# The last group's gates inside the Fourier stage, and three weight blocks loaded behind it

## What was changed

The order of steps: the last group (m = 7) leaves its `ga`, `u` and `mix` out of the main list, and `steps_2` puts one of these twelve behind each of the first twelve Fourier steps (now called F1, F2, F3). The four channel groups get a syb buffer each, and there are three TT buffers in place of two. The gate tiles of m = 7 use PSUM banks 6 and 7, the first Fourier steps the double banks 8 to 10. `win` and `winc` are one buffer for each block. Two blocks of `winc` are loaded at `wcl` as before, and three behind the stores of the Fourier results. The gates of channel groups 0 and 1 are read back at the first Fourier step, and the x tiles 2 to 5 of layer 1 after the last.

```diff
-            for h in range(4):
+            for h in range(4 if m < 7 else 0):
...
-        for part, lo, hi in ((gates, 25, 31), (part1, 40, 130), (part2, 141, 199), (part3, 199, 202), (part4, 232, 246)):
+        for part, lo, hi in ((gates, 25, 31), (part1, 40, 130), (part2, 141, 199), (part3, 199, 202), (part4, 226, 236)):
...
     def steps_2():
-        out = [("S1", (0, i)) for i in range(4)]
+        four = [("F1", (0, i)) for i in range(4)]
         for g in range(5):
             for i in range(4):
-                out += [("S1", (g + 1, i))] if g < 3 else []
-                out += ([("S2", (g - 1, i))] if g > 0 else []) + ([("M2", (g, i))] if g < 4 else [])
+                four += [("F1", (g + 1, i))] if g < 3 else []
+                four += ([("F3", (g - 1, i))] if g > 0 else []) + ([("F2", (g, i))] if g < 4 else [])
+        gates = []
+        for h in range(4):
+            gates += [("ga", (7, h)), ("u", (7, h))] + ([("mix", (7, h - 1))] if h else [])
+        gates.append(("mix", (7, 3)))
+        out = []
+        for i, s_ in enumerate(four):
+            out += [s_] + gates[i:i + 1]
         return out
...
-    S1, S2 = steps_1(), steps_2()
+    S1 = steps_1() + steps_2()
...
# pe
-            z, n = take(key)
+            z, n = take(key, (6, 7), 1) if key[1] == 7 and key[0] in ("ga", "u") else take(key)
...
+                z, n = take((w, g, i), (8, 9, 10) if (w, g) in (("F1", 0), ("F1", 1), ("F2", 0)) else (8, 9, 10, 11), 2)
...
# act
+            if (w, k) == ("Vc", 0):
+                e.wait_ge(*C.at("consl", 1))
+                e.activation(out=esink[:], in_=esink[:], func=AF.Exp).then_inc(*C.done("esx", 0))
+                e.wait_ge(*C.at("syl", 2))
+                e.wait_ge(*C.at("syl", 3))
...
# pool
             elif w == "wcl":
...
-                for blk in (2, 0, 1, 3, 4):
-                    e.dma_start(out=ap(winc, blk * 4096, [[1, 4096]]), in_=d_win1.ap()[:, blk * 4096:(blk + 1) * 4096]
-                                ).then_inc(*C.landed("wlc", blk, blk))
+                for blk in (2, 0):
+                    winc_load(blk)
...
         for g in range(3):
             for i in range(4):
-                e.wait_ge(*P.emptied(("S2", g, i)))
...
+                e.wait_ge(*P.emptied(("F3", g, i)))
+            e.tensor_copy(out=yh[:, g, :], in_=syb[g][:, 0:256]).then_inc(*C.done("yh", g))
+            if g < 2:
+                e.wait_ge(*C.at("yh", g))
+                e.wait_ge(*C.at("syl", g))
+                winc_load((1, 3)[g])
+            if g == 1:
+                winc_load(4)
...
# sp
+            if (w, k) == ("F1", (0, 0)):
+                for j in range(29, 32):
+                    e.wait_ge(*C.at("sts", j))
...
+                for g in range(2):
+                    e.dma_start(out=syb[g][:], in_=d_sgb.ap()[:, g, :]).then_inc(*C.landed("sgl", g, g))
...
+            if (w, k) == ("gb", (7, 1)):
-            if (w, k) == ("gb", (7, 3)):
                 for j in range(29, 32):
                     e.wait_ge(*C.at("stx", j))
                 e.wait_ge(*P.filled(("turn", 7, 3)))
...
+        for g in (2, 3):
+            e.dma_start(out=syb[g][:], in_=d_sgb.ap()[:, g, :]).then_inc(*C.landed("sgl", g, g))
+        for i in range(4):
+            e.wait_ge(*P.filled(("F2", 0, i)))
+        x1_load(0)
+        x1_load(1)
+        for g in range(4):
+            for i in range(4):
+                e.wait_ge(*P.emptied(("F3", g, i)))
+            if g < 3:
+                e.dma_start(out=d_yT.ap()[:, 4 + g, :], in_=syb[g][:]).then_inc(*C.landed("syl", g, g))
+        e.dma_start(out=d_yT.ap()[:, 7, 0:512], in_=syb[3][:, 0:512]).then_inc(*C.landed("sye", 0, 0))
...
+        x1_load(2)
+        x1_load(3)
+        for g in range(3):
+            e.wait_ge(*C.at("syl", g))
+        e.wait_ge(*C.at("sye", 0))
+        e.dma_start(out=yTg[1][:], in_=d_yT.ap()[:, :, 256:512]).then_inc(*C.landed("yl", 2, 1))
+        e.dma_start(out=d_yT.ap()[:, 7, 512:S], in_=syb[3][:, 512:S]).then_inc(*C.landed("syl", 3, 3))
+        x1_load(4)
+        x1_load(5)
```

More of the change, by code:

```diff
@@ L222, in build @@
     ek = M.sub(40960)
+    late_at = ek.at + 16384
+    M.sub(128)
     rk = M.sub(M.end - M.at - 64)
-    win = wk.again().t("win", [128, 5, 8, 512], BF16)
+    a = wk.again()
+    win = {blk: a.t("win%d" % blk, [128, 8, 512], BF16) for blk in (3, 1, 4, 2, 0)}
     a = wk.again()
     GT = [a.t("GT%d" % g, [128, 32, 128], BF16) for g in range(4)]
-    syb = [a.t("syb0", [128, S], BF16)]
+    a = Map(nc, late_at, 24704)
+    syb = [a.t("syb%d" % i, [128, S], BF16) for i in range(2)]
+    TT = [None, a.t("TT1", [128, 32, 130], BF16)]
     a = ek.again()
@@ L246, in build @@
     mod1, gx1 = a.t("mod1", [128, 3 * D]), a.t("gx1", [128, D])
-    winc = ek.again().t("winc", [128, 5, 8, 512], BF16)
+    a = ek.again()
+    winc = {blk: a.t("winc%d" % blk, [128, 8, 512], BF16) for blk in (2, 0, 1, 3, 4)}
     r = rk.again()
@@ L265, in build @@
     ya = [r.t("ya%d" % i, [128, 512], BF16) for i in range(3)]
+    ya_end = r.at
     sgo = [r.t("sgo%d" % i, [128, 512], BF16) for i in range(3)]
@@ L279, in build @@
     XR.append(r1.again().t("XR3", [128, 8, 512], BF16))
[L280 to L283, removed]
+    TT[0] = Map(nc, ya_end, 8352).t("TT0", [128, 32, 130], BF16)
+    b = Map(nc, r1.at + 8192, ya_end - r1.at - 8192)
+    TT.append(b.t("TT2", [128, 32, 130], BF16))
+    syb += [b.t("syb%d" % i, [128, S], BF16) for i in (2, 3)]
+    yh = b.t("yh", [128, 4, 256], BF16)
     b = Map(nc, stg_at, 8192)
@@ L460, in stage_of @@
         return awst_[l][slot_of(l, cb) % len(awst_[l])]
+    TT_OF = (0, 1, 0, 2)
     BLOCKS = (("c", 0), ("c", 1), ("w", -1), ("w", 0), ("w", 1))
@@ L491, in pe @@
         ring = [0, 0, 0]
+        user = [None] * 8
         def take(key, banks=(0, 1, 2, 3, 4, 5), which=0):
@@ L495, in take @@
             ring[which] += 1
+            for half in ((z,) if z < 8 else (2 * z - 16, 2 * z - 15)):
+                if user[half] and user[half][1] != z:
+                    e.wait_ge(*P.emptied(user[half][0]))
+                user[half] = (key, z)
             return z, n
@@ L530, in proj @@
             for k in range(8):
-                i = e.matmul(out=P.f[z][:], lhsT=h[:, k, h0:h0 + 128], rhs=w[:, blk, k, :], start=k == 0, stop=k == 7)
+                i = e.matmul(out=P.f[z][:], lhsT=h[:, k, h0:h0 + 128], rhs=w[blk][:, k, :], start=k == 0, stop=k == 7)
             i.then_inc(P.full[z], 1)
         def projT(key, h, blk, c, nt):
-            z, n = take(key)
+            z, n = take(key, (6, 7), 1) if key[1] == 7 and key[0] in ("ga", "u") else take(key)
             e.wait_ge(P.free[z], n)
             for k in range(8):
-                i = e.matmul(out=P.f[z][:, 0:nt], lhsT=win[:, blk, k, c * 128:(c + 1) * 128], rhs=h[:, k, :], start=k == 0, stop=k == 7)
+                i = e.matmul(out=P.f[z][:, 0:nt], lhsT=win[blk][:, k, c * 128:(c + 1) * 128], rhs=h[:, k, :], start=k == 0, stop=k == 7)
             i.then_inc(P.full[z], 1)
@@ L595, in pe @@
                 m, h = k
-                z, n = take((w,) + k)
+                z, n = take((w,) + k, (6, 7), 1) if m == 7 else take((w,) + k)
                 for j in range(4):
@@ L650, in pe @@
                          ).then_inc(P.full[z], 1)
+            elif w in ("F1", "F2", "F3"):
+                g, i = k
+                z, n = take((w, g, i), (8, 9, 10) if (w, g) in (("F1", 0), ("F1", 1), ("F2", 0)) else (8, 9, 10, 11), 2)
+                if w == "F1":
+                    if k == (0, 0):
+                        e.wait_ge(*C.at("tabs", "tabi"))
+                        e.wait_ge(*C.at("tabs", "fc"))
+                    e.wait_ge(*C.at("xrl", i))
+                elif w == "F2":
+                    if i == 0:
+                        e.wait_ge(*C.at("tpad", g // 3))
+                        for jc in range(4):
+                            e.wait_ge(*P.emptied(("F1", g, jc)))
+                else:
+                    e.wait_ge(*P.emptied(("F2", g, i)))
+                e.wait_ge(P.free[z], n)
+                if w == "F1":
+                    for jj in range(8):
+                        for r2 in range(2):
+                            r_ = slice(64 * r2, 64 * r2 + 64)
+                            i_ = e.matmul(out=P.f[z][:, r2 * 512 + jj * 64:r2 * 512 + (jj + 1) * 64], lhsT=XR[i][r_, jj, g * 128:(g + 1) * 128],
+                                          rhs=tab1[r_, i * 8 + jj, :], start=True, stop=True)
+                elif w == "F2":
+                    for s in range(8):
+                        i_ = e.matmul(out=P.f[z][:, s * 128:(s + 1) * 128], lhsT=GT[g][:, 8 * i + s, :], rhs=fc[:, 0:128], start=True, stop=True)
+                else:
+                    for s in range(8):
+                        T_, sl = TT[TT_OF[g]], 8 * i + s
+                        o, t0 = s * 128, 384 if sl == 0 else 0
```

(174 more changed lines are left out.)

3 lines of the change are left out of this document (2 added, 1 removed).

## What the kernel has to compute

```python
def mixer_ab(h, w_in, v_g, s_w, s_b, w_out):      # h (B, 4096, 1024)
    z = h @ w_in
    u, v, g_a, x_b, g_b = jnp.split(z, [A_W, 2 * A_W, 3 * A_W, 3 * A_W + B_W], axis=-1)   # 512 each
    v = layer_norm(v, v_g).reshape(bsz, L // CHUNK, CHUNK, A_HEADS, A_HEAD_DIM)
    sv = jnp.einsum('bnphc,hqp->bnqhc', v, s_w) + s_b.T[:, :, None]
    y_a = u * sv.reshape(bsz, L, A_W) * jax.nn.silu(g_a)
    xb = x_b.reshape(bsz, L, B_GROUPS, B_GROUP_DIM).astype(jnp.float32)
    f = jnp.real(jnp.fft.fft2(xb, axes=(1, 3), norm='ortho')).astype(h.dtype).reshape(bsz, L, B_W)
    y_b = f * jax.nn.silu(g_b)
    return jnp.concatenate([y_a, y_b], axis=-1) @ w_out

# reference, layer 0, then layer 1
    x = x + gate * mixer_ab(h, ...)
    h = rms_norm(x, norm_g[1]) * (1.0 + scale) + shift
    q, k, v, g = split_c(h @ w_in_c)              # 1024 x (1024 + 256 + 256 + 1024): five blocks of 512 columns
    o = window_attention(rope(q), rope(k), v, k_ctx, v_ctx, sink)
    x = x + gate * ((o * jax.nn.silu(g)) @ w_out_c)
```

## Where the time went without the edit

| | us |
|---|---|
| median of 3 runs | 1261.34 (1260.12 to 1261.53) |
| the profiled execution: its time, and the span of its slowest core | 1265.46, 1263.1 |
| PE / DVE / ACT / POOL busy | 1163.9 / 770.7 / 621.3 / 424.7 |
| mean granted TensorE clock, by core | 0.975 to 0.983 |

### Its profile

How to read it: one execution, slowest core, us unless ns; L and a number is a source line. 1 busy time by engine, 2 the same in 40 slices (tenths; PEclk the granted TensorE clock), 3 DMA queues, 4 the chain that set the end, 5 groups by cost and what they waited for, 6 DMA issues and landing times.

```text
span 1263.1 us, 29674 instructions; the slowest of 8 cores (1245.5 to 1263.1 us)
## 1 busy us (share of the span) xinstructions
PE 1163.9 (92%) x9560; PEld 589.1 (47%) x9560; DVE 770.7 (61%) x1445; ACT 621.3 (49%) x828; POOL 424.7 (34%) x512
## 2 busy tenths in 40 slices
PE   2697899998999996789999999999999999999997
PEld 0443345543444455434444545455454554545544
DVE  0324456644445345547877777777777777778775
ACT  1013231331321135227766667666676666766775
POOL 0203254631454210123333333334333343342432
PEclk9998999998998999989999999999999999999999
DMA  9997443427774967400211211112122121122101
GB/s 271 200 195 211 143 124 103 142 68 231 238 249 98 184 161 251 158 22 3 77 66 37 89 54 63 64 53 89 37 72 71 37 89 54 53 72 70 37 19 67
DMA packets 61506, 136.51 MB, mean 108 GB/s; under 512 B 6064, under 2 KB 40240, under 8 KB 55472
## 3 DMA queue, kind: packets, MB, share of 16 engines
q1 hardware_dynamic: 50128, 114.67, 28.5%
q0 software_dynamic: 2016, 11.57, 5.6%
q10 hardware_dynamic: 9216, 8.39, 2.0%
HBM read 112.62 MB, written 33.55 MB: 116 GB/s over the span
## 4 chain that ended last, share of the span: by engine, by line
PE 80%; DMA 7%; issue 4%; DVE 3%; POOL 2%; SPq 2%; ACT 1%; ACTq 0%; POOLq 0%; DVEq 0%
PE p L769 22%; PE p L539 10%; PE p L756 9%; PE p L827 9%; PE p L793 7%; PE p L813 6%; PE p L531 5%; PE p L739 4%; DMA xb_scratch<-s_xbo 2%; DMA s_awstl<-ada_w 2%; DMA s_adab<-ada_b 2%; PE p L552 1%; PE p L506 1%; DMA sgb_scratch<-s_sgo 1%; PE p L515 1%
## 5 line engine op out<-in xcount | busy, mean ns | idle before, releaser
L963 ACT ACTIVATE s_PT<-p 128x1024 bf16<-128x1024 f32 x316 | 309.7, 1023 | 77.4 <-PE p L793 77.2
L769 PE MATMUL p<-s_winc,s_hTl 128*128 128x512 bf16 x1280 | 298.7, 380 | 0.0
L769 PEld LDWEIGHTS p<-s_winc,s_hTl 128*128 128x128 bf16 x1280 | 119.8, 98 | 144.0 <-issue 17.0
L539 PE MATMUL p<-s_hT,s_win 128*128 128x512 bf16 x768 | 181.0, 384 | 4.5 <-ACT s_sga L836 1.7
L531 PE MATMUL p<-s_win,s_hT 128*128 128x512 bf16 x512 | 124.4, 395 | 8.4 <-DVE s_vh L1026 4.4
L1409 POOL TENSOR_TENSOR s_og<-s_on,s_sgl 128x512 bf16<-128x512 f32 x64 | 102.7, 1605 | 65.5 <-DVE s_on L1269 48.9
L756 PE MATMUL p<-s_wout,s_yTg 128*128 128x512 bf16 x480 | 115.3, 384 | 6.2 <-DMA s_yTg<-yT_scratch 6.2
L827 PE MATMUL p<-s_wo,s_ogT 128*128 128x512 bf16 x512 | 120.6, 380 | 0.3 <-DVE s_sgl L1234 0.3
L539 PEld LDWEIGHTS p<-s_hT,s_win 128*128 128x128 bf16 x768 | 74.1, 99 | 96.2 <-issue 17.2
L1248 DVE TENSOR_TENSOR s_PT<-s_PT,s_maskb 128x1024 bf16<-128x1024 bf16 x124 | 115.3, 930 | 3.6 <-ACT s_PT L963 3.5
L1398 POOL TENSOR_TENSOR s_qr<-s_ra,s_rb 128x512 bf16<-128x512 f32 x64 | 87.9, 1374 | 82.1 <-DVE s_rb L1227 82.0
(11 more groups left out here) (167 smaller groups left out, 1754.4 us busy)
## 6 DMA issues: line engine op xcount, KB each, us to landing
s_xt<-x SPq DMA_DIRECT2D x32, 512.0 KB, 11.3
s_x1t<-x SPq DMA_DIRECT2D x32, 512.0 KB, 3.6
out<-s_x1t SPq DMA_DIRECT2D x32, 512.0 KB, 2.6
s_awst<-ada_w SPq DMA_DIRECT2D x12, 1024.0 KB, 13.2
s_awstl<-ada_w SPq DMA_DIRECT2D x12, 1024.0 KB, 6.5
s_yTg<-yT_scratch SPq DMA_DIRECT2D x15, 512.0 KB, 4.7
s_win<-w_in_ab POOLq DMA_DIRECT2D x5, 1024.0 KB, 17.4
s_winc<-w_in_c POOLq DMA_DIRECT2D x5, 1024.0 KB, 25.1
```

What stands on the lines that cost most here:

```text
L539: i = e.matmul(out=P.f[z][:, 0:nt], lhsT=win[:, blk, k, c * 128:(c + 1) * 128], rhs=h[:, k, :], start=k == 0, stop=k == 7)
L769: i = e.matmul(out=P.f[z][:], lhsT=hT1[k % 2][:, kk, :], rhs=winc[:, blk, kk, :], start=kk == 0, stop=kk == 7)
L963: e.activation(out=PT[i % NP][:], in_=ap(P.f[z], 0, [[1, 1024]]), func=AF.Exp, scale=0.125).then_inc(P.free[z], 1)
```

## Expected

TensorE was taken to bound the kernel until 460 us, then never to be full in the Fourier stage and layer 1's start. Terms: 4.7 + 1.5 - 1 = 5 us less, giving 1256.5 us, range 1248 to 1266.

## On the chip

Change in run time: +0.32%.

The change made the kernel slower: 1263.48 us (median of 9 runs, 1260.29 to 1267.35) against 1260.95 us for the kernel before in the same comparison, a ratio of 1.0032 with a 95% interval of 1.0017 to 1.0047, or 4.0 us. The ratio leaves disturbed executions out and is not that of the two medians, which lie 2.5 us apart. The profiled execution took 1265.66 us; its slowest core, 6, has a span of 1263.9 us.

A forecast was written before the change was run, and what follows sets the result against it.

The forecast's parts named there:

- The late blocks are harmless in the likeliest case: Late weight loads, Fourier stage into layer 1: three blocks, 19 us of a full DMA, set against the gain, not in the sum.
- the slower outcome: Late loads crowd the DMA; blocks, x tiles and TensorE's instructions come some 12 us late, giving 1268 us; chance of slower 0.20.
- The gates between the Fourier steps win 5 us: First twelve Fourier steps: 13.8 us of gates and products set between them, 4.7 + 1.5 - 1 = 5 us less.
- 4.7 of idle time: TensorE from 460 us: idle time of the stage's first 20 us, 2.92 + 1.79 = 4.7 us, can be won.
- The clock term: Start of the Fourier stage, clock at 0.83: about 1.5 us of the lowered clock can be won.
- the 1 us for the banks: Gates among the Fourier steps: PSUM banks 6 and 7 alone for twelve gate tiles cost perhaps 1 us.
- The rest of the stage with its issue time stays: Fourier stage behind the gates: no gate stands there, so it stays, with 4.91 us of issue at 498 us.
- XR comes about 4 us sooner and is no obstacle: Before the first Fourier steps: xb stores and XR loads come about 4 us sooner and meet TensorE at about 455 us.

## Looking back

### Why the prediction was wrong

The prediction was 1256.5 us, 5 us faster. The kernel became 4.0 us slower (ratio 1.0032, 1.0017 to 1.0047). Times from the common point are medians of the eight cores, counted from the last of the short matmuls that spread layer 1's norm row, near 390 us.

**The main cause: three weight blocks were moved from a place where the DMA cost nothing to the place where it is on the path.** With these three loads left out and all else of the change kept, the kernel ran at 0.9957 of the kernel before, so they cost 0.75% or 9.5 us. With the gates ahead of the Fourier stage, as before, the stage started as soon with all five blocks loaded early as with only two (68.5 against 68.8 us from the common point): up to there the early loads were free. No core waited for a weight block in any kernel. Late, the loads cost in two ways:

- Block 1 loads in the last third of the stage, from 99 to about 111 us after the common point. Loaded late alone, it cost 2.6 us (uncertain by 3); TensorE's idle time that the profile calls issue rose from 4.5 to 7.6 us, and the stage ended 2.9 us later. The Fourier steps are hundreds of matmuls of 0.2 us, and their stalls go with the load on the DMA in the stage: loading four x tiles there as well took issue to 9.2 us. The traces show what these stalls wait for: the eight kernels have 181 of them over 0.5 us, from 60 to 125 us after the common point, and each one ends 0.9 to 1.7 us (median 1.4) after a packet on the queue that the profile calls q8, instruction, has ended. So TensorE stands waiting for its next instructions. Such packets come some 7 us apart, so this is no chance. That a weight block makes them late is inferred from the comparison of the runs; how it does so is not shown. The Trainium skill says in "Runtime: NRT & Kernel Launch", section "Instruction fetch mechanics", that an engine's sequencer fetches its next page of instructions over a DMA queue of its own, at a cost that is mostly hidden. The packets agree with the queue; the cost isn't hidden in this stage, where issue is 4.4 to 9.2 us on the median core, by the kernel.
- Blocks 3 and 4 load across the end of the stage. Loaded late alone, they cost 5.0 us (uncertain by 3). In the changed kernel they held 49.8% of the 16 DMA engines for 30 us, and on that core a store of 128 KB took 12.7 us to land, against 1.7 us without the three late loads (medians of eight cores 12.5 and 1.9). The load that reads the Fourier result back (tile yTg) waits for this store. It took no longer by the late blocks (medians 8.2 and 8.1 us), but started later, and TensorE waited 0.9 to 6.0 us for it on seven of eight cores. On the four cores that waited 4.9 us or more, the granted clock had fallen from 1.00 to 0.50, and the next eight products took 3.57 us in place of 1.89. The issuers differ, GpSimd for the weights and SyncE for store and load. The Trainium skill states in "DMA: Bandwidth & Descriptors", section "Issuing engines are not separate DMA queues", that DMAs of all issuers run on the same 16 engines and interleave; the store's two landing times agree.

Step by step:

1. **The late blocks are harmless in the likeliest case: wrong, and the step that failed.** The prediction counted them at 19 us of a full DMA and put them into the slower outcome, with 12 us (1268 us, outside its own range), but entered nothing for them in its sum. The size named for the worse case was near the truth (9.5 us), and of the three things that it feared would come late, the instructions did and the blocks did not. The times that it worked out were only those of block 3 and its own first use. The harm was done to others on the same engines: to a small store, its read-back, and the stalls of the stage.
2. **The gates between the Fourier steps win 5 us (4.7 of idle time and 1.5 of lowered clock, less 1 for the PSUM banks): right in kind, far too large.** With the late loads out of the way, the gates inside the stage were worth about 1.9 us against the gates ahead of it (0.9957 against 0.9972, intervals overlapping; the traces end 2.0 us earlier). The idle time filled by 2.5 us and not by 4.7: in the same 20 us of work TensorE is busy 18.8 us in place of 16.3. The chain had shown the read-back of the gates with 7.34 us, but TensorE worked through most of it; in the 20 us from 460 us it waited 1.2 us behind the gates' product (syb) and 1.6 us for GT. The clock term came about as entered: from 50 to 117 us after the common point the mean granted clock was 0.95 in place of 0.92 (cores 0.92 to 0.96, and 0.88 to 0.93), 2 us at most; no run takes it alone, nor the 1 us for the banks. And of the some 15 us of work moved (13.8 us of gates and products, about 1 us of mixing) only 12.5 us came off the time before the stage. TensorE now waits 1.7 us for the tile s_vh, of the last layer norm, right ahead of the first Fourier matmul; that the gates had covered this wait is argued from the order of the steps.
3. **The rest of the stage with its issue time stays: wrong, in both directions.** The same change gives each group a gate buffer and moves four x tiles and some constants out of the stage. Without the late blocks, and with the gates ahead as before, that kernel was at 0.9972, 3.5 us faster than before, with issue at 4.4 us in place of 8.2. These were not taken apart, but the x tiles are part of it: loaded in the stage again beside the late blocks, they took issue from 7.5 to 9.2 us and the stage's end from 115.7 to 118.3 us. The late block 1 took this gain back: issue was 7.5 us in the changed kernel. The prediction had no term for either.
4. **XR comes about 4 us sooner and is no obstacle: right.** The last of the XR loads landed 59.7 us after the common point in place of 64.0. The first Fourier matmul came 12.5 us earlier, and what it waited for was VectorE, not XR.

The terms then are, against the kernel before: about -3.5 us for the buffers and the late x tiles (a run that also loaded three blocks less, whose early loads had delayed nothing up to the stage), -1.9 us for the interleaving, +9.5 us for the late blocks, together +4.1 us. They add up to the 4.0 us measured by the way they were taken, each as the step from one run to the next, so the sum confirms nothing; each term is uncertain by about 2 to 3 us.

The x tiles, which also load beside the store now, are not the cause: loaded early again, they left the 20.3 us from the first output projection to the first product that reads yTg as they were, and the kernel was at 1.0046. Nor is the order of the gates: put ahead of the stage again, with the late blocks kept, the kernel was at 1.0029.

### What to carry to other kernels

When a buffer plan pushes loads to a later time, price them by what else is in flight there, not by when their own reader needs them: a store of 128 KB behind two blocks of 1 MB took 12.5 us in place of 1.9 to land here, and everything that waits for it moves by as much. A stage of very short instructions on TensorE also pays for megabytes that pass beside it, although none of them is for it. A wait of some 5 us on TensorE is dearer than it looks: the work behind it started at half the clock here. Where one change bundles a reordering with a move of loads, time it with the loads left out before judging the reordering.

### What was not expected of the hardware

- The stalls called issue followed the DMA load of the stage: 4.4 and 4.5 us with no late weight block and no x tiles 2 to 5 in it, 4.7 us with two blocks that start some 8 us before its end, 7.6 us with one block of 1 MB that starts 17 us before it, 9.2 us with all three blocks and the four x tiles. In the kernel before, with the x tiles and no weight block in the stage, they were 8.2 us.
- Those stalls, 181 over 0.5 us in eight traces, all end 0.9 to 1.7 us after a packet of the instruction queue q8. The profile's word issue, in a stage of short matmuls, can be read against that queue.
- A megabyte of these weights held the DMA for twice the time of one of the other transfers: in the 30 us of the changed kernel shown above, 2.24 MB took 49.8% of 16 engines, 6.7 us for each MB, and 3.94 MB on the other queue 40.3%, 3.1 us for each MB (30 us times the share, by the MB). Two things differ and no run takes them apart: the queue, and that these weights lie in device memory as float32 and land as bfloat16, so that each MB counted stands for two that are read.
